# Per-layer embedding products moved ahead of the gate products in the last stage of a decoder block

### What does this kernel compute?

```python
for i in range(DEPTH):                                   # DEPTH is 1
    ...
    h = layer_norm(DN_ALPHA * x + mix, ln1_g[i], ln1_b[i])
    moe = hierarchical_moe(h, w_coarse[i], b_coarse[i], w_fine[i], b_fine[i],
                           w_gate[i], w_up[i], w_down[i])
    y = layer_norm(DN_ALPHA * h + moe, ln2_g[i], ln2_b[i])
    ple = (p[i] @ w_ple_proj[i]) * jax.nn.sigmoid(y @ w_ple_gate[i])
    x = layer_norm(DN_ALPHA * y + ple, ln3_g[i], ln3_b[i])
```

### What does the change do?

The p products of all eight tiles are made ahead of the first gate product and are copied by ScalarE from PSUM into xh, the buffer that held h. So h lives in six buffers now: two of their own, and four (hq_rest) that lie over w_ple_proj and its high and low parts and are loaded after the last p product; tiles 6 and 7 reuse buffers as they come free. All of p is loaded at once, during the experts. Weight pieces are loaded with w_ple_proj first, and each row of them is split once its own piece has landed; GpSimd takes five rows instead of four. VectorE makes both parts of the turned p. TensorE has no dummy matmuls here any more, and turns y of the next tile between the two gate halves of a tile; the gate uses two pairs of PSUM banks in turn. On VectorE the steps per tile are now: last norm of the tile before, residual sum of the tile two ahead, low part of y of the next tile, layer norm of the tile two ahead. Longer runs of removed lines are left out below, as the functions before are shown above.

```diff
-        h01 = [at(f"h01{t}", [P, D], f32, RING + SLOT + GU + 8192 + t * 4096) for t in range(2)]
+        hq = [at(f"hq{j}", [P, D], f32, RING + SLOT + GU + 8192 + j * 4096) for j in range(2)]
+        hq_rest = at("hq_rest", [P, 4, D], f32, RING + GU)
+        pa = at("pa", [P, TT, DP], f32, RING + 2 * SLOT + 24576)
...
-        POOL_HIGHS = 4
+        POOL_HIGHS = 5
+        REST = 16 * (NE // SLOTS + 1)
         last0 = (NE - 1) // SLOTS * SLOTS
         def h_tile(t):
-            return h01[t][:, :] if isinstance(t, int) and t < 2 else xh[:, bass.ds(t, 1), :].rearrange("q a n -> q (a n)")
+            return hq[t % 6][:, :] if t % 6 < 2 else hq_rest[:, t % 6 - 2, :]
+        def ple_landed(k):
+            return part_in[0][4 if k < KP else (k - KP) // 2]
...
-            sp_end = sp.value_load(bnd[0:1, last0 + 1:last0 + 2], min_val=1, max_val=MAXB - 1)
-            sp.wait_ge(down_done, sp_end)
+            def loaded(k):
+                sp_end = sp.value_load(bnd[0:1, last0 + k:last0 + k + 1], min_val=1, max_val=MAXB - 1)
+                return sp_end
             wpg_v = w_ple_gate[0].rearrange("(k q) n -> q k n", q=P)
...
+            def load_gate(c):
+                sp.dma_start(wgr[:, 2 * c:2 * c + 2, :], wpg_v[:, 2 * c:2 * c + 2, :]).then_inc(part_in[0][c], 16)
+            sp.wait_ge(down_done, loaded(1))
+            sp.wait_ge(part_in[SLOTS - 1][4], REST - 16)
+            sp.dma_start(wpr[:, :, :], w_ple_proj[0].rearrange("(k q) n -> q k n", q=P)).then_inc(part_in[0][4], 16)
+            sp.wait_ge(part_in[SLOTS - 1][5], REST - 16)
+            load_gate(0)
+            sp.wait_ge(gu_done, loaded(3))
+            sp.wait_ge(part_in[0][4], REST)
+            sp.dma_start(pa[:, :, :], p[0].rearrange("a (t q) n -> q (a t) n", q=P)).then_inc(p_in, 16)
+            sp.wait_ge(part_in[0][0], REST)
+            load_gate(1)
+            sp.wait_ge(p_in, 16)
+            load_gate(2)
+            sp.wait_ge(part_in[0][1], REST)
+            load_gate(3)
+            sp.wait_ge(down_done, loaded(2))
             for v, dst in ((ln2_g, g2), (ln2_b, b2)):
                 sp.dma_start(dst[:, :], bc_row(v)).then_inc(ln2_in, 16)
             h_tiles = h_dram.rearrange("(t q c) n -> q t (c n)", q=P, c=NQ)
             for t in range(2):
-                sp.dma_start(h01[t][:, :], h_tiles[:, t, :]).then_inc(h_again[0], 16)
+                sp.dma_start(h_tile(t), h_tiles[:, t, :]).then_inc(h_again[0], 16)
+            out_rows = out.rearrange("a (t q) n -> (a t) q n", q=P)
             sp_all = sp.value_load(bnd[0:1, NE:NE + 1], min_val=NE, max_val=MAXB - 1)
...
+            sp.wait_ge(ple_done, TT)
+            sp.wait_ge(yp_in[0], 32)
+            sp.wait_ge(yp_in[1], 32)
+            sp.dma_start(hq_rest[:, :, :], h_tiles[:, 2:6, :]).then_inc(h_again[1], 16)
             for b in range(2):
                 sp.wait_ge(y_stored[b], ((sp_all + 1) >> 1) * (16 * NQ))
                 sp.wait_ge(gath[b], (sp_all >> 1) * 16 + 32)
...
+            sp.wait_ge(hbt_ready, sp_all + 1)
             for v, dst in ((ln3_g, g3), (ln3_b, b3)):
                 sp.dma_start(dst[:, :], bc_row(v)).then_inc(ln3_in, 16)
-            for t in range(2, 4):
-                sp.wait_ge(yt_done, t - 1)
-                load_tile(t, t % 2)
             for t in range(TT):
-                if t + 4 < TT:
-                    sp.wait_ge(yt_done, t + 3)
-                    load_tile(t + 4, t % 2)
+                if t in (1, 2):
+                    sp.wait_ge(z3_ready, t)
+                    sp.dma_start(h_tile(t + 5), h_tiles[:, t + 5, :]).then_inc(h_again[t - 1], 16)
...
+            def high3(k):
+                act.wait_ge(ple_landed(k), REST)
                 whole, hi, lo = ple_parts(k)
                 nc.scalar.activation(hi, whole, CP).then_inc(wgh_ready, 1)
-            def gate_half(t, c, first=False):
+            def keep_product(t):
+                act.wait_ge(ple_done, t + 1)
+                nc.scalar.activation(xh[:, t, :], bank(5 - 2 * (t % 2), 2), CP).then_inc(pr_ready, 1)
+            def gate_half(t, c):
                 act.wait_ge(gate_done, 2 * t + c + 1)
-                if not first:
+                if t:
                     act.wait_ge(z3_ready, t)
-                nc.scalar.activation(sg3[:, c * 512:(c + 1) * 512], bank(3 + c), ACT.Sigmoid).then_inc(sig3_ready, 1)
+                nc.scalar.activation(sg3[:, c * 512:(c + 1) * 512], bank(3 + 2 * (t % 2) + c), ACT.Sigmoid).then_inc(sig3_ready, 1)
             def deviation3(t):
                 act.wait_ge(var3_ready, t + 1)
...
             def scale_h(t):
-                act.wait_ge(*((h_again[0], 32) if isinstance(t, int) and t < 2 else (h_again[1], 16)))
+                act.wait_ge(h_again[t % 6 >= 2 or t == TT - 1], (32, 32, 16, 16, 16, 16, 48, 32)[t])
                 nc.scalar.activation(h_tile(t), h_tile(t), CP, scale=ALPHA).then_inc(w1_ready, 1)
-            def last_tile(t, b, at_least):
+            def keep_y(t):
                 act.wait_ge(y2_ready, t + 1)
-                nc.scalar.activation(h_tile(t), yt[b][:, :], CP, scale=ALPHA).then_inc(y_kept, 1)
+                nc.scalar.activation(h_tile(t), yt[t % 2][:, :], CP, scale=ALPHA).then_inc(y_kept, 1)
+            def high_y(t):
                 act.wait_ge(yt_done, t + 1)
...
+                nc.scalar.activation(yTh[t % 2][:, :, :], bank(0, 2).rearrange("q (k m) -> q k m", k=KC), CP).then_inc(yth_ready, 1)
+            keep_product(0)
+            for k in range(POOL_HIGHS, KP + KC):
+                high3(k)
+                if k == POOL_HIGHS + 1:
+                    keep_product(1)
+            scale_h(0)
+            keep_product(2)
+            scale_h(1)
+            keep_product(3)
+            deviation2(0)
+            keep_product(4)
+            high_y(0)
+            keep_y(0)
+            keep_product(5)
+            deviation2(1)
+            keep_product(6)
+            keep_product(7)
+            scale_h(2)
+            for t in range(TT):
+                if t:
+                    deviation3(t - 1)
+                gate_half(t, 0)
+                if t + 1 < TT:
+                    high_y(t + 1)
+                    keep_y(t + 1)
+                if t + 2 < TT:
                     deviation2(t + 2)
...
+                if t + 3 < TT:
+                    scale_h(t + 3)
+                gate_half(t, 1)
...
-            for k in range(KP + KC):
+            def low3(k):
                 if k < POOL_HIGHS:
                     dve.wait_ge(wgh_pool, k + 1)
                 else:
                     dve.wait_ge(wgh_ready, k + 1 - POOL_HIGHS)
                 whole, hi, lo = ple_parts(k)
                 V.tensor_tensor(lo, whole, hi.bitcast(f32), SUB).then_inc(wgl_ready, 1)
-            dve.wait_ge(ln2_in, 32)
+            def split_p(t):
+                dve.wait_ge(pt_done, t + 1)
+                if t >= 2:
+                    dve.wait_ge(ple_done, t - 1)
+                turned = bank((2, 7)[t % 2])[:, 0:DP].rearrange("q (k m) -> q k m", k=KP)
+                own(V.tensor_copy(pTh[t % 2][:, :, :], turned))
+                V.tensor_tensor(pTl[t % 2][:, :, :], turned, pTh[t % 2][:, :, :].bitcast(f32), SUB).then_inc(ptl_ready, 1)
+            def low_y(t):
+                dve.wait_ge(yth_ready, t + 1)
+                V.tensor_tensor(yTl[t % 2][:, :, :], bank(0, 2).rearrange("q (k m) -> q k m", k=KC),
+                                yTh[t % 2][:, :, :].bitcast(f32), SUB).then_inc(ytl_ready, 1)
             def finish_tile(t, b, at_least):
                 n = t * 4
                 dve.wait_ge(sig3_ready, 2 * (t + 1))
-                dve.wait_ge(ple_done, t + 1)
                 if at_least >= 1:
                     dve.wait_ge(n3_ready, t)
-                V.tensor_tensor(z3[:, :], sg3[:, :], bank(5, 2), MUL).then_inc(ln3_own, 1)
+                V.tensor_tensor(z3[:, :], sg3[:, :], xh[:, t, :], MUL).then_inc(ln3_own, 1)
                 dve.wait_ge(ln3_own, n + 1)
                 dve.wait_ge(y_kept, t + 1)
                 V.tensor_tensor(z3[:, :], h_tile(t), z3[:, :], ADD).then_inc(z3_ready, 1)
...
...
+            for step in (low3, 0), (low3, 1), (split_p, 0), (split_p, 1), (low3, 2), (low3, 3), (low3, 4), (split_p, 2), \
+                    (low3, 5), (low3, 6), (split_p, 3), (low3, 7), (low3, 8), (split_p, 4), (low3, 9):
+                step[0](step[1])
+            dve.wait_ge(ln2_in, 32)
+            residual(0, 0)
+            normalise2(0, 0)
+            split_p(5)
+            split_p(6)
+            residual(1, 1)
+            low_y(0)
+            split_p(7)
+            normalise2(1, 1)
+            for t in range(TT):
+                if t:
+                    finish_tile(t - 1, (t - 1) % 2, t - 1)
+                if t + 2 < TT:
+                    residual(t + 2, t % 2)
+                if t + 1 < TT:
+                    low_y(t + 1)
+                if t + 2 < TT:
+                    normalise2(t + 2, t % 2)
```

(87 more changed lines are left out.)

13 lines of the change are left out of this document (1 added, 12 removed).

### What does the profiler show before the change?

The page is one execution under the profiler, slowest core; times in us unless marked ns, Lnnn a source line. Parts: engine busy times, 40 slices in busy tenths (PEclk is TensorE's granted clock), DMA queues, the critical chain, the costliest instruction groups (busy, mean ns, idle before and its releaser), DMA issues.

```text
span 1040.8 us, 24819 instructions
## 1 busy us (share of the span) xinstructions
PE 920.5 (88%) x9634; PEld 650.4 (62%) x9634; DVE 479.2 (46%) x782; ACT 256.4 (25%) x401; POOL 320.0 (31%) x374
## 2 busy tenths in 40 slices
PE   5999999799998887989979888699896899599996
PEld 4887777378886455656747555456654565387774
DVE  4299999965544511211212111112121124799864
ACT  4246354531111000111101111011110013265652
POOL 3096594800000131222212222122221124333531
PEclk9999999899998898999999989989998899799998
DMA  8211500653029599999999999999999997823111
GB/s 241 81 41 42 182 1 7 234 215 131 39 103 396 219 380 413 419 413 408 417 417 404 399 418 413 408 416 418 411 413 407 399 356 248 304 71 132 66 55 46
DMA packets 72251, 275.37 MB, mean 265 GB/s; under 512 B 11500, under 2 KB 35112, under 8 KB 47536
## 3 DMA queue, kind: packets, MB, share of 16 engines
q1 hardware_dynamic: 50192, 246.43, 59.3%
q0 software_dynamic: 6624, 17.29, 5.0%
q10 hardware_dynamic: 15360, 10.51, 3.1%
HBM read 257.66 MB, written 23.07 MB: 270 GB/s over the span
## 4 chain that ended last, share of the span: by engine, by line
DMA 46%; PE 29%; DVE 17%; issue 4%; ACT 1%; POOL 1%; SPq 0%; POOLq 0%; ACTq 0%; DVEq 0%
DMA gu_w<-in_w_gate_dram 21%; DMA gu_w<-in_w_up_dram 12%; DMA wd_w<-in_w_down_dram 10%; PE ps L378 7%; PE ps L380 7%; PE ps L379 7%; DVE ps L1100 6%; PE ps L1609 3%; DMA wcs<-in_w_in_dram 2%; DMA xh<-h_dram 1%; DVE xh L1370 1%; PE ps L1552 1%; PE ps L1623 1%; DVE yt L1372 1%; DVE diag L1069 1%
## 5 line engine op out<-in xcount | busy, mean ns | idle before, releaser
L1609 PE MATMUL ps<-gu_w,hTb 128*32 128x256 f32 x5056 | 314.4, 398 | 64.6 <-DMA gu_w<-in_w_up_dram 32.2
L1609 PEld LDWEIGHTS ps<-gu_w,hTb 128*32 128x32 f32 x5056 | 192.8, 114 | 173.4 <-issue 95.8
L1292 DVE STREAM_TRANSPOSE hTb<-hcur 128x256 f32<-128x256 f32 x80 | 52.5, 657 | 343.9 <-PE ps L1609 339.0
L1623 PE MATMUL ps<-wd_w,aT 128*32 128x256 f32 x2528 | 158.3, 383 | 0.0
L1623 PEld LDWEIGHTS ps<-wd_w,aT 128*32 128x32 f32 x2528 | 97.6, 112 | 45.8 <-issue 3.7
L1100 DVE SCALAR_TENSOR_TENSOR ps<-uT,prm,ps 128x512 f32<-128x512 f32 x184 | 122.3, 746 | 0.0
L714 POOL COPY gidx<-gtab 128x1 int32 (+1 forms) x82 | 15.2, 185 | 344.9 <-DVE hTb L1292 304.1
L939 ACT ACTIVATE sg<-ps 128x128 f32<-128x128 f32 x81 | 22.6, 279 | 341.1 <-PE ps L1609 335.8
L719 POOL DMA_INDIRECT hblk<-h_dram,gidx x82 | 84.1, 1025 | 71.3 <-POOL hcur L747 68.7
L378 PE MATMUL ps<-xTh,wch 128*128 128x512 f32 x192 | 77.8, 405 | 4.3 <-DVE wcl L1038 4.3
L380 PE MATMUL ps<-xTh,wcl 128*128 128x512 f32 x192 | 75.3, 392 | 0.0
(11 more groups left out here) (222 smaller groups left out, 1171.5 us busy)
## 6 DMA issues: line engine op xcount, KB each, us to landing
wd_w<-in_w_down_dram SPq DMA_DIRECT2D x64, 1024.0 KB, 8.4
gu_w<-in_w_gate_dram SPq DMA_DIRECT2D x64, 1024.0 KB, 8.2
gu_w<-in_w_up_dram SPq DMA_DIRECT2D x64, 1024.0 KB, 8.6
y_dram<-yb ACTq DMA_DIRECT2D x320, 32.0 KB
wcs<-in_w_in_dram SPq DMA_DIRECT2D x12, 512.0 KB, 4.4
xh<-in_x_dram SPq DMA_DIRECT2D x4, 1024.0 KB, 10.0
wor<-in_w_out_dram SPq DMA_DIRECT2D x4, 1024.0 KB, 8.1
xh<-in_x_dram SPq DMA_DIRECT2D x2, 2048.0 KB, 7.8
```

What stands on the lines that cost most here:

```text
L1292: V.transpose(hTb[:, :, :], hcur[:, :].rearrange("q (i k) -> q k i", k=KC)).then_inc(hbt_ready, 1)
L1609: ins = T.matmul(ps[j * BT:(j + 1) * BT, 0, 0:2 * FQ].rearrange("q (a n) -> q a n", a=2), hTb[:, k, :], gu_w[s][:, :, k, j * FQ:(j + 1) * FQ],
L1623: ins = T.matmul(ps[j * BT:(j + 1) * BT, 3, 0:DQ], aT[:, k, :], wd_w[s][:, k, j * DQ:(j + 1) * DQ], start=(k == 0), stop=(k == KF - 1))
```

### How long did it take before?

| what | value |
|---|---|
| median of 3 runs | 1045.59 us (1042.87 to 1047.27) |
| the profiled execution's own time | 1042.72 us |
| its span | 1040.8 us |
| busy share of the span: PE, DVE, ACT, POOL | 88%, 46%, 25%, 31% |
| 880 to 890 us: busy PE, DVE; granted clock | 10.00, 10.00 us; 1.00 |
| 890 to 900 us: busy PE, DVE; granted clock | 3.95, 9.75 us; 0.74 |
| 900 to 910 us: busy PE, DVE; granted clock | 4.39, 5.35 us; 0.58 |
| 910 to 920 us: busy PE, DVE; granted clock | 10.00, 9.25 us; 1.00 |
| 970 to 980 us: busy PE, DVE; granted clock | 8.74, 9.75 us; 1.00 |
| 1020 to 1030 us: busy PE, DVE; granted clock | 10.00, 1.81 us; 1.00 |

### Faster or slower?

Faster: a run takes 0.78% less time than it did.

The changed kernel takes 1036.60 us (median of 11 runs, 1029.17 to 1041.52), the kernel before beside it 1045.03 us (11 runs, 1041.78 to 1047.27). The ratio is 0.9922, with a 95% interval of 0.9898 to 0.9947. The profiled execution took 1037.71 us, its span 1035.7 us.

A forecast was written before the change was run, and what follows sets the result against it. VectorE was to set the pace after the change: tile 2 near 913 us, about 8 us, five rounds of 15.4 us, 7 us, last gate product ending near 1018 us, tail 10.3 us: span 1028 us; predicted 1032 us, range 1021 to 1040 us.

The forecast's parts named there:

- TensorE as the limit from tile 2 on: Last stage before the change: products end at 1030.53 us with TensorE nearly full; VectorE close behind, 16.8 us a round.
- The change moves 22.4 us of TensorE's work: Last stage: eight p products of 2.80 us each move into TensorE's dummy or waiting time; VectorE then sets the pace.
- 13 us from the last low part of y to the last product: Last tile: after the last low part of y, the last gate product takes 11.5 to 12 us, ending near 1018 us.
- VectorE's round loses the low part of p and the wait for the high part of y: Middle tiles: VectorE's round loses 0.42 us and 0.9 to 1.3 us, one sum stays held, leaving about 15.4 us.
- The five rounds: After tile 2's round: five VectorE rounds of 15.4 us lead to 998 us.
- The rest of h waits for the last p product: Start of last stage: load waits until near 904 us, lands near 912 us; tile 2's residual starts 2 to 3 us later.
- 12.8 us less in the span: Whole kernel: the span falls to 1028 us, 12.8 us less than before.
- the rest of tile 2's round: From the start of tile 2's residual near 913 us, VectorE's round has about 8 us left.
- The strongest way to the other side: VectorE's middle rounds: both residual sums held by GpSimd, round near 18 us; with the later h, 1047 us.

### Why the gain came, and why it was smaller than forecast

**The main cause of the outcome.** Cut at points that have the same sums, norms and low parts of y ahead of them in both kernels, the last stage got 6.7 us shorter (164.3 to 157.6 us) by one loss and two gains.

- The start lost 5.9 us. From the last expert block to the residual sum of tile 2 it took 50.2 us instead of 44.3 us, since the rest of h is loaded only after the last p product.
- The tiles behind it won 4.6 us, 94.3 us instead of 98.9 us up to the last low part of y. VectorE sets the pace there, with GpSimd in its way, before and after the change. Its round fell from 17.0 to 15.8 us, in the main because the residual sum of the tile two ahead now runs while ScalarE makes the high part of y that VectorE waited for; the low part of p (0.42 us) left the round too. With only this order of VectorE's steps put back in the changed kernel, the round was 17.5 us and this stretch 101.9 us, and the kernel took 1047.92 us where the kernel before took 1043.77 us beside it: 0.55% slower instead of 0.8% faster. So the gain stands on this order.
- The last tiles won 8.0 us, 13.1 us instead of 21.1 us from the last low part of y to the last product step. There TensorE sets the pace. Before, it still had the rest of tile 6's gate product, tile 7's, and two p products to make; in the changed kernel only the last microsecond of tile 6's gate product and the whole of tile 7's are left. With 10 of 12 matmuls of each p product left out of the kernel before, the stretch took 16.6 us, so the p products are 4.5 us of the 8.0 us. With the turns of y put back ahead of both gate halves in the changed kernel it took 15.4 us, so their place is 2.3 us.

**The change moves 22.4 us of TensorE's work into time in which it idled, and VectorE then sets the pace: right on VectorE, wrong on TensorE before the change.** The forecast had TensorE as the limit from tile 2 on and VectorE close behind. But VectorE set the pace of the middle tiles already. With 10 of 12 matmuls of each p product left out of the kernel before, 18.7 us of TensorE's work, it took 1040.60 us instead of 1043.23 us, and its four middle rounds took 67.6 us instead of 67.9 us. In the changed kernel, with a third of the gate's matmuls left out, they took 63.0 us instead of 63.2 us. TensorE's work counted only in the last tiles, where the forecast had 13 us from the last low part of y to the last product, and 13.1 us were measured to the last product step.

**VectorE's round loses the low part of p and the wait for the high part of y, and the sum stays held by GpSimd, which leaves 15.4 us: right in kind, 0.4 us too short.** The round measured 15.8 us. The low part of p (0.42 us) and a wait of 0.9 to 1.3 us went, as forecast. A wait of 0.5 us came in, which the forecast had not seen: ScalarE scales the next tile of h and changes its table before the second sigmoid half, and VectorE waits for that half. With the scaling and the table load (1.04 and 1.28 us) between square root and sigmoid, the profile of the changed kernel has these ScalarE rows:

```profile
938.86 0.29 ACT L1005 ACTIVATE sd<-mv,epsv 128x1 f32<-128x1 f32 x1 [3.10 <-DVE mv L1421]
939.06 1.04 ACT L1010 ACTIVATE hq_rest<-hq_rest 128x1024 f32<-128x1024 f32 x1
940.12 1.28 ACT L997 ACT_TABLE_LOAD   x1
941.41 0.60 ACT L997 ACTIVATE sg<-ps 128x512 f32<-128x512 f32 x1
```

The five rounds took 78.4 us (926.31 to 1004.75 us) instead of 77 us: four of 15.7 to 15.8 us and a fifth of 15.3 us.

**The rest of h waits for the last p product, near 904 us, lands near 912 us, and tile 2 starts near 913 us: the step that failed most, in its size.** The load left at 907.75 us, took 8.73 us, and tile 2's residual sum began at 917.70 us, 7.1 us later than before the change instead of 2 to 3 us. Of the 4.7 us missed, 1.3 us lie ahead of the last stage, whose expert blocks ended at 867.49 instead of 866.21 us. Some 0.7 us are the load itself, and the rest, 2.7 us, is in the main how late the p products ran. ScalarE, whose queue also stores the experts' outputs, sat behind a store until 877.72 us and copied the first product at 880.23 us, and TensorE waited 4.27 us for y of tile 0 with three products still to make, since the turn of y stands ahead of them. This is how the chain runs in the trace; no run took the wait for the store away. With two of those three products in front of the turn the last one ended 5.3 us earlier, counted from the end of the experts. This moved tile 2 by 3.0 us only, and the kernel's time not clear of noise (1037.05 us, ratio 0.9930 to the kernel before, against 0.9922). With the h of tile 2 in a buffer of its own, loaded early, the stretch up to the first product step took 54.1 instead of 58.8 us, and the kernel 1033.38 us (ratio 0.9906 to the kernel before, against 0.9922).

**12.8 us less in the span: 5.1 us less in the profiled execution, 8.4 us by the medians.** From a span of 1028 us to 1035.7 us, 4.7 us of the difference are tile 2's late start. Another 2.3 us lie between it and the last low part of y, 94.3 us instead of 92 us: 0.6 us in the rest of tile 2's round (8.6 us instead of 8 us), 1.4 us in the five rounds and 0.2 us behind them. Behind the last product step came 10.6 us instead of 10.3 us, and what remains is rounding. The forecast's terms up to the last gate product add up to 1016.5 to 1017 us, though, where it says near 1018 us; the low part of y, with 1.28 us from its start to that of the product, was not among them. All these misses go the same way. By the medians the gain is 8.4 us, nearer to the forecast than the 5.1 us of the two traces; that part is the spread between executions, and no trace here explains it.

**The strongest way to the other side, both sums held and a round of 18 us, did not happen.** One sum of two was held, for 2.0 us, as before. That it is GpSimd which holds it was shown: with its two operations cut to 8 columns of 1024 the sum took 1.28 us instead of 3.3 us, the round 13.7 us, and the kernel 1021.59 us (ratio 0.9758). The Trainium skill, SBUF — State Buffer, section "Who interferes with whom", has it that a VectorE instruction with two SBUF inputs contends with a GpSimd instruction that reads SBUF, that the port pair which they share is an exclusive lock, and that the order of issue decides who blocks. The trace agrees. GpSimd's two operations of that round were these:

```profile
947.56 3.40 POOL L788 TENSOR_TENSOR ob<-ob,g 128x1024 f32<-128x1024 f32 x1 [6.54 <-DVE ob L1399]
951.03 3.23 POOL L790 TENSOR_TENSOR ob<-ob,b 128x1024 f32<-128x1024 f32 x1
```

The held sum, which reads two SBUF tensors, began at 948.70 us and ended at 952.04 us, 1.1 us after GpSimd's first operation (950.96 us). The low part of y, one of whose two sources is in PSUM, took its 1.21 us beside GpSimd's second.

**What the prediction did not price.** Turning y of the next tile between the two gate halves leaves the middle rounds alone (63.3 us with the turns put back, 63.2 us without), but with the turns back ahead of both halves the last three tiles took 41.8 us instead of 35.6 us and the kernel 1042.23 us (ratio 0.9969). Without it more than half of the gain is lost, at the end.

**What stays open.** The end of the expert stage moved by up to 8 us between profiled executions (862.6 to 870.8 us). Whether the changed kernel's earlier weight loads, which run beside the last expert blocks, have a part in that was not tried. Nor was the swap of VectorE's two steps tried by itself in the kernel before, so how much it would bring there without the moved p products is open. And with GpSimd's operations cut to 8 columns the kernel's time fell by 15 to 17 us, of which the last stage shows 10.2 us; the rest has no explanation in the traces.

### What carries over to other kernels?

Before work is taken off the busiest engine, look for the round of each engine in the stretch in question: here TensorE was busy 88% of the span before the change, and 18.7 us taken off it bought 2.6 us, won in the last tiles alone. Cut two kernels at points that have the same work ahead of them; a step that the change has moved across the cut shows as a gain on one side and a loss on the other. Where an engine works in a fixed order, put work that is ready into the time in which another engine makes the next input; that single swap of two steps was worth 11.4 us of a stage of 157.6 us. When a buffer is laid over operands of work that was moved ahead, its load inherits the end of that work, so look at what the load releases.

### What did the hardware show that was not expected?

- The clock of TensorE fell where it had slack. In the middle rounds of the changed kernel the granted clock was 0.92 on average and 0.83 from 980 to 990 us, and behind an idle gap of 3.73 us matmuls went at 0.43 us a piece (969.70 to 971.84 us) instead of 0.23 us, the lower of its two levels (1.2 GHz against 2.4 GHz). With a third of the gate's matmuls left out it was 0.83 over the four rounds. The middle did not get longer by it (63.0 us there, 63.2 us in the changed kernel), as TensorE had waits to spare.
- A load that left 5.3 us earlier, counted from the end of the experts, landed only 3.0 us earlier: with two of the last three p products ahead of the turn of y it took 10.99 us instead of 8.73 us, with a gather at its side. From 903 to 918 us, which holds the load in both executions, the DMA engines moved the same 4.2 MB.
- The holding went both ways. GpSimd's operations, 2.4 us each when nothing met them (1020.68 us), were recorded with 3.2 to 3.4 us in the middle rounds, in which one of VectorE's two sums had begun ahead of each; a stretched record, with no idle time, is all that shows it.
